# Two projection phases: the order of the first loads, of the first product, and the place of the zero-margin stores

## The edit

The weights of the first unit are loaded by the sync queue, right behind the first token tile and the norm row and ahead of tiles 1 and 2, with semaphores of their own; GpSimd issues only the later units. ScalarE takes a square root of a constant at once, before the first tile is there. The first unit's rounding and splitting are done in two halves, with the first tile's between them. TensorE does the first product before it transposes the second tile. The two zero stores of a block are issued behind the store of that block's first piece.

```diff
@@ gpsimd
+            nc.gpsimd.memset(eps[:], NORM_EPS).then_inc(s_eps, 1)
             nc.gpsimd.memset(zero[:], 0.0).then_inc(s_zero, 1)
-            nc.gpsimd.memset(eps[:], NORM_EPS)
...
-            for u, (c, n) in enumerate(units):
+            for u in range(1, n_units):
                 for i, r, ks in parts(u):
...
+                    pool.wait_ge(s_ws, r - RAW + 1)
+                    load_raw(pool, u, i, r)
@@ sync
             sp.dma_start(norm_sb, norm_row).then_inc(s_norm, 16)
+            for i, r, ks in parts(0):
+                load_raw(sp, 0, i, r)
             for t in range(1, XB):
                 load_x(t)
...
-            for b in range(ch_blocks):
-                sp.dma_start(ch_out[:, b, 0:FRONT], zero[:, 0:FRONT]).then_inc(s_zst, 16)
-                sp.dma_start(ch_out[:, b, FRONT + SEQ + NS:], zero[:]).then_inc(s_zst, 16)
...
                 sp.dma_start(dst, stage[j][:, 0:w]).then_inc(s_st[j], 16)
+                if what[0] != "tok" and what[2] == 0:
+                    sp.dma_start(ch_out[:, b, 0:FRONT], zero[:, 0:FRONT]).then_inc(s_zst, 16)
+                    sp.dma_start(ch_out[:, b, FRONT + SEQ + NS:], zero[:]).then_inc(s_zst, 16)
@@ scalar
-            act.wait_ge(s_id, 1)
+            act.wait_ge(s_eps, 1)
+            A(stat[0][:, 3:4], eps[:], ACT.Sqrt)
             root(0)
-            round_weights(0)
+            round_weights(0, slice(0, 2))
             round_x(0)
+            round_weights(0, slice(2, PARTS))
             root(1)
             round_weights(1)
@@ vector
             scale_x(0)
-            split_weights(0)
+            split_weights(0, slice(0, 2))
             split_x(0)
+            split_weights(0, slice(2, PARTS))
             scale_x(1)
             split_weights(1)
@@ tensor
             transpose_tile(0)
-            for n, (u, what) in ORDER:
+            product(0, *ORDER[0][1])
+            transpose_tile(1)
+            for n, (u, what) in ORDER[1:]:
                 if u == 0 and what[1] + 1 < NT:
                     transpose_tile(what[1] + 1)
                 product(n, u, what)
```

More of the change, by code:

```diff
@@ L113, in project_phase @@
         tanh = [flat[:, j * 512:j * 512 + CHN] for j in range(2)]
+        s_w0 = [sem(f"first_raw{j}_loaded") for j in range(RAW)]
         s_w = [sem(f"raw{j}_loaded") for j in range(RAW)]
@@ L133, in project_phase @@
         s_id = sem("ident_ready")
+        s_eps = sem("eps_ready")
         s_zero = sem("zeros_ready")
@@ L183, in width, with loaded, load_raw @@
             return units[u][1] if what[0] == "tok" else CHN
+        def loaded(r):
+            return (s_w0[r], 16) if r < RAW else (s_w[r % RAW], 16 * (r // RAW))
+        def load_raw(eng, u, i, r):
+            c, n = units[u]
+            at = KD * c + i * HK * n
+            eng.dma_start(raw[r % RAW][:, :, 0:n], w_in[:, at:at + HK * n].rearrange("p (k n) -> p k n", k=HK)).then_inc(loaded(r)[0], 16)
         @block.gpsimd
         def _(pool):
+            nc.gpsimd.memset(eps[:], NORM_EPS).then_inc(s_eps, 1)
             nc.gpsimd.memset(zero[:], 0.0).then_inc(s_zero, 1)
-            nc.gpsimd.memset(eps[:], NORM_EPS)
             nc.gpsimd.memset(ident[:], 0.0)
@@ L272, in round_x, with round_weights @@
                 A(xnT_hi[:, :, t * P:(t + 1) * P].bitcast(F32R), turned[:], ACT.Copy).then_inc(s_xh, 1)
-            def round_weights(u):
+            def round_weights(u, which=slice(0, PARTS)):
                 if u >= BUFS:
@@ L277, in round_weights @@
                 n = units[u][1]
-                for i, r, ks in parts(u):
-                    act.wait_ge(s_w[r % RAW], 16 * (r // RAW + 1))
+                for i, r, ks in parts(u)[which]:
+                    act.wait_ge(*loaded(r))
                     A(w_hi[u % BUFS][:, ks, 0:n].bitcast(F32R), raw[r % RAW][:, :, 0:n], ACT.Copy).then_inc(s_wh, 1)
@@ L363, in split_x, with split_weights @@
                                         ALU.subtract).then_inc(s_xs, 1)
-            def split_weights(u):
+            def split_weights(u, which=slice(0, PARTS)):
                 n = units[u][1]
-                for i, r, ks in parts(u):
+                for i, r, ks in parts(u)[which]:
                     dve.wait_ge(s_wh, r + 1)
```

## The program it belongs to

```python
def rmsnorm(x, w):
    xf = x.astype(jnp.float32)
    return xf * lax.rsqrt(jnp.mean(xf * xf, -1, keepdims=True) + NORM_EPS) * w.astype(jnp.float32)

# even layer:  D_MODEL = 1024, 2048 prompt tokens and 8 x 8 sample tokens
p = jnp.einsum('bld,de->ble', rmsnorm(h, norm_w), w_in).astype(jnp.float32)
# ... retention and RWKV-7 heads on p, token shift on SHIFT_W of its channels
# odd layer
p = jnp.einsum('bld,de->ble', rmsnorm(h, norm_w), w_in).astype(jnp.float32)
qkv, z, b_raw, a_raw = jnp.split(p, [...], axis=-1)
xp = jnp.concatenate([s_conv.astype(jnp.float32), qkv], axis=1)
qkv = jax.nn.silu(sum(xp[:, j:j + L] * conv_w[j] for j in range(GDN_CONV)))
# ... gated DeltaNet heads
```

## Baseline

| What | Value |
|---|---|
| time before, median of 3 | 3197.33 us (3196.75 to 3203.38) |
| the profiled execution, its own time | 3214.98 us |
| its span in the trace | 3213.2 us |
| PE busy | 3022.5 us, 94% |
| DVE busy | 1860.8 us, 58% |
| ACT busy | 1032.3 us, 32% |
| granted TensorE clock, mean | 0.954 |
| odd projection, first and last tile transposed | 1621.8 and 1739.3 us |
| PE idle in 1650 to 1662 us, 1662 to 1748 us | 0.66 us, 0 us |

### One profiled run, no edit

The page is one execution under the profiler, slowest core; times in us unless marked ns, Lnnn a source line. Parts: engine busy times, 40 slices in busy tenths (PEclk is TensorE's granted clock), DMA queues, the critical chain, the costliest instruction groups (busy, mean ns, idle before and its releaser), DMA issues. The chain is left out here.

```text
span 3213.2 us, 89229 instructions
## 1 busy us (share of the span) xinstructions
PE 3022.5 (94%) x38684; PEld 2754.9 (86%) x38684; DVE 1860.8 (58%) x3858; ACT 1032.3 (32%) x2333; POOL 546.5 (17%) x543
## 2 busy tenths in 40 slices
PE   8999999994999999999969999999995899999997
PEld 8999999993888888887769999999995788888885
DVE  4311222325677777776444166667765777677776
ACT  4211111113343334432166122222223344334441
POOL 0000000002333333332300000000002221112221
PEclk9999999995899999999779999999997999999998
DMA  5321221115233333333353122122114222222232
GB/s 163 100 72 60 73 71 63 66 48 174 61 119 107 117 116 122 105 117 110 121 157 115 60 68 76 61 72 74 61 47 140 66 80 78 74 68 81 81 107 105
DMA packets 219941, 293.73 MB, mean 91 GB/s; under 512 B 31904, under 2 KB 163104, under 8 KB 219552
## 3 DMA queue, kind: packets, MB, share of 16 engines
q1 hardware_dynamic: 209760, 255.97, 25.0%
q0 software_dynamic: 9792, 32.06, 3.2%
HBM read 192.32 MB, written 95.64 MB: 90 GB/s over the span
## 5 line engine op out<-in xcount | busy, mean ns | idle before, releaser
L350 DVE SCALAR_TENSOR_TENSOR po_stage<-po_work,po_cw,po_stage 128x424 f32<-128x424 f32 (+1 forms) x360 | 232.1, 645 | 27.6 <-issue 0.9
L462 PE MATMUL po_ps<-po_xnT_hi,po_w_hi 128*128 128x424 f32 x960 | 205.0, 355 | 0.0
L462 PE MATMUL po_ps<-po_xnT_hi,po_w_lo 128*128 128x424 f32 x960 | 204.4, 355 | 0.0
L462 PE MATMUL po_ps<-po_xnT_lo,po_w_hi 128*128 128x424 f32 x960 | 204.1, 354 | 0.0
L259 ACT ACTIVATE po_work<-po_ps 128x424 f32<-128x424 f32 (+1 forms) x120 | 61.7, 515 | 408.2 <-PE po_ps L462 408.2
L462 PEld LDWEIGHTS po_ps<-po_xnT_hi,po_w_hi 128*128 128x128 f32 x960 | 180.2, 188 | 5.2
L462 PEld LDWEIGHTS po_ps<-po_xnT_hi,po_w_lo 128*128 128x128 f32 x960 | 180.4, 188 | 4.5
L462 PEld LDWEIGHTS po_ps<-po_xnT_lo,po_w_hi 128*128 128x128 f32 x960 | 180.2, 188 | 4.6
L462 PE MATMUL pe_ps<-pe_w_hi,pe_xnT_hi 128*128 128x256 f32 x1088 | 154.5, 285 | 0.7 <-issue 0.7
L462 PE MATMUL pe_ps<-pe_w_hi,pe_xnT_lo 128*128 128x256 f32 x1088 | 152.7, 283 | 0.0
L462 PE MATMUL pe_ps<-pe_w_lo,pe_xnT_hi 128*128 128x256 f32 x1088 | 152.7, 283 | 0.0
(11 more groups left out here) (447 smaller groups left out, 7290.4 us busy)
## 6 DMA issues: line engine op xcount, KB each, us to landing
me_ring<-scratch_w_lo SPq DMA_DIRECT2D x68, 512.0 KB, 3.9
mo_c<-scratch_ch_o SPq DMA_DIRECT2D x51, 512.0 KB, 3.7
scratch_ch_o<-po_stage SPq DMA_DIRECT2D x96, 212.0 KB, 1.9
scratch_tok_e<-pe_stage SPq DMA_DIRECT2D x136, 128.0 KB, 1.9
pe_raw<-in_w_in_e POOLq DMA_DIRECT2D x56, 256.0 KB, 4.2
me_xs<-scratch_ch_e SPq DMA_DIRECT2D x17, 768.0 KB, 6.5
po_raw<-in_w_in_o POOLq DMA_DIRECT2D x48, 256.0 KB, 3.8
scratch_ch_e<-pe_stage SPq DMA_DIRECT2D x52, 212.0 KB, 1.9
```

Source lines behind the costliest of these rows:

```text
L350: return nc.vector.scalar_tensor_tensor(out=o, in0=a, scalar=s, in1=b, op0=op0, op1=op1)
L462: last = nc.tensor.matmul(out, left.bitcast(F32R), right.bitcast(F32R), start=(i == 0 and k == 0), stop=(i == 2 and k == KD - 1))
```

## Timing with the edit

Change in run time: -0.44%.

| | before | changed |
|---|---|---|
| first timing, median | 3200.01 us (6 runs, 3196.75 to 3206.46) | 3185.04 us (6 runs, 3182.97 to 3190.07) |
| ratio, 95% interval | | 0.9956 (0.9943 to 0.9968) |
| second timing, median | 3200.51 us (19 runs) | 3188.01 us (10 runs) |
| ratio, 95% interval | | 0.9959 (0.9939 to 0.9979) |
| profiled execution, its own time | 3214.98 us | 3190.07 us |

The change makes the kernel faster by 0.44%, which is 14.1 us of 3200 (10 to 18 us by the interval). The second timing gives 0.41%, 13.1 us (7 to 20 us). The two spans differ by 24.9 us, more than the medians do, because the profiled execution of before was a long one; so the traces are compared phase by phase, each from its own start. The ratios and their intervals are those on record; a ratio is not the quotient of the two medians, and the two can differ by some us.

A forecast was written before the change was run, and what follows sets the result against it. TensorE was taken to bound both projections once under way; 8 us from the odd projection's wait and clock plus 1.5 us from the openings made 9.5 us, so 3188 us, from 3181 to 3194.

The forecast's parts named there:

- The step on the wait and the clock: Odd projection, fourth token tile: TensorE's 6.4 us wait goes, with 1.7 us of slow work behind it, about 8 us.
- The step on the opening: Opening of both projections: first product some 4 us earlier, mostly lost by the third tile; together 1.5 us.
- The table load: Opening, first tile's path: one table load of 1.28 us and the other's wait leave it.
- The way to the other side: Channel stages: zero stores delay results' stores, 37 blocks lose 0.9 us each, 33 us, giving 3221 us; slower, chance 0.05.

## Looking back

### Why the prediction was right

**The main cause.** In the kernel before, the odd projection's sync queue issued 48 small zero stores, 25.3 us in all (0.53 us from one start to the next), ahead of the fourth token tile's load. That load went out 28.4 us into the phase, and TensorE stood idle for 6.34 us. With the stores moved behind each channel block's first piece the load goes out at 8.9 us, the wait is gone, and the odd projection, from its first load to its last matmul, takes 782.0 us where it took 791.3 (781.9 against 791.4 in a second pair of traces). With that part of the change alone it took 783.65 us, 7.7 us less than before. With the new opening alone it took 792.3 us, 1 us more. With the stores issued by GpSimd, from 12.9 to 38.4 us into the phase, it took 783.4 us: the in-order place of the stores cost the time, their traffic did not.

**The step on the wait and the clock, about 8 us.** The prediction added 6.4 us of idle time (the row has 6.34) and 1.7 us of matmuls that run slowly behind it, and both parts came out. It took the whole wait for a matter of the queue, though 1.28 us of it was a table load of ScalarE between the late tile's square and its root; the wait went whole all the same, for the tile was ready early. From the third tile's transposes to the fifth's the kernel before needed 21.4 us (21.0 in its second trace) and the changed one 13.3: 8.1 and 7.7 us. The profile of before has 0.83 of full clock in the 12 us behind the wait (1650 to 1662 us) and 1.00 from 1662 us on; after the change it has 1.00 around the fourth tile's transposes, and the matmuls behind them run at the short times at once. The Trainium skill, in "TensorE: Matmul & The Clock Gate", section "What's actually happening", says that the array is throttled by default and that activity releases it. The traces agree, with 1.82 us to the next start for eight matmuls after the wait and 0.96 us for later ones.

**The step on the opening, 1.5 us in both projections.** The prediction held that the first product would start some 4 us sooner, and that nearly all of it would be lost, since one product instead of two now covers the third tile's rounding, root and scaling. The first product did start 4.5 us sooner in the even projection and 4.2 us sooner in the odd one (12.35 us into the phase against 16.57). The wait that it forecast, 4.2 us of work behind 2.9 us of product, came out as 1.2 us ahead of the third tile's transposes in each. What it left out is that all matmuls of the first product now run slowly: that product takes 5.28 us where it took 3.51 in the even projection, and 5.36 us where it took 4.48 in the odd one. The even projection was given about 1.2 us; its third tile came 0.2 us sooner in the first pair of traces and 1.1 us in the second, and its last matmul starts 0.1 to 1.0 us sooner. The odd one was given 0 to 1 us, and its third tile came 1.0 to 1.6 us sooner. So the total of 1.5 us holds with the unpriced slow product against it, which is in part luck. With the second tile transposed first again the wait went, the odd projection took 781.6 us and the even one ended 0.6 to 1.2 us sooner still: product first is not where the gain is. No run parts the early weights from the early table load.

**The table load.** Taken early, it leaves the path: ScalarE's square root of a constant loads it before the first tile is there. In the odd projection the first tile's transposes begin 6.8 us into the phase and no longer 8.2, which is one load of 1.28 us and a little. In the even one, where two loads stood in that path, they begin at 7.8 us and no longer 10.2. The Trainium skill, in "ScalarE: Activation LUTs", section "What ACT_TABLE_LOAD costs", gives about 1283 ns measured for the load itself; the traces agree with 1.28 us for each. It adds a drain, about 2.66 us in all for a change of table; the trace of before has no such drain, for the root starts 1.35 us after the sums are read (6.74 to 8.09 us).

**The way to the other side.** The zero stores might have held up the results' stores in the channel stages, for 33 us. They did not. From the first to the last channel product's first group TensorE needs 551.9 us before and after, and in the even projection's channel stage 297.4 us before and after. The rows are matmuls of before, then of the changed kernel, then one of the changed kernel's two zero stores of a block, each with least, median and greatest duration in ns and the start of the first and the last:

```profile
L462 PE MATMUL po_ps<-po_xnT_hi,po_w_hi x960: 348/356/360, 1849.9 to 2401.8; 128*128 128x424 f32 x192
```

```profile
L476 PE MATMUL po_ps<-po_xnT_hi,po_w_hi x960: 348/356/360, 1832.6 to 2384.5; 128*128 128x424 f32 x192
```

```profile
L240 SPq DMA_DIRECT2D scratch_ch_o<-po_zero x24: 432/433/577, 1846.1 to 2378.2; - x24
```

**The sum.** 9.5 us were predicted, 3188 us, counted from the 3197.33 us of the first three runs of before. Beside the changed kernel, before took 3200.01 us, so that the same saving would have given 3190.5 us; that the measured 3185.04 us lies only 3 us from the forecast is in part the lower starting point. The two projections give 9.3 to 9.6 us (odd) and 0.1 to 1.0 us (even), 9.4 to 10.6 together. The whole kernel gained 14.1 us by its first timing (10 to 18) and 13.1 us by the second (7 to 20), so some 3 to 5 us more than the traced stretches explain, though the interval of the second timing holds 9.4 to 10.6 us as well, and that of the first begins at 10.2 us. Those 3 to 5 us would have to lie in the mixing phases, which no line of the change touches. There one and the same kernel before differs by 18.4 us between two traces, and the two kernels' second traces agree to 0.2 us. Whether the change shortens the mixing at all stays open; variation of this size is enough to make the difference, and no run shows a mechanism.

### What to carry to other kernels

An in-order issuing queue is a resource with a length: count the issues that stand ahead of the first load that a loop needs, at what each takes of the queue (0.53 us here), and move those that nobody waits for behind the loads that somebody waits for. A wait of TensorE can cost more than its idle time, here 1.7 us on top of 6.3, for the work behind it runs at the lower clock first; the new wait of 1.2 us cost under 0.1 us on top. An earlier first product is worth only what reaches the next engine's step: here 4 us at the first product were 0.2 to 1.6 us two tiles on. And where a kernel's untouched phases vary by more than the change is worth, measure the phase that it touches from its own start.

### What the runs showed of the hardware

The length of the untouched mixing phases differs from execution to execution, by 18.4 us between two traces of the same kernel, with nearly the same busy time on DVE, ACT and POOL, and on TensorE 6.5 us more busy time in each of the two phases where the granted clock was lower (0.91 against 0.92, 0.94 against 0.95).

The moment at which the clock rises in the opening varies also. With the same opening, the first product of the even projection started at 13.29, 13.14 and 13.07 us in three traces and its third group took 1.71, 1.61 and 1.08 us to the next start, so that the second tile's transposes started at 18.57, 18.33 and 17.73 us. From the start of that third group to the second product it is 2.86, 2.40 and 1.98 us, and the even projection's last matmul starts at 724.2, 723.6 and 723.0 us.

Not every wait brings the lower clock. Behind the wait of 6.34 us the transposes take 1.62 us to the next start; behind the changed kernel's wait of 1.22 us they take 0.85 us, where those without a wait take 0.79, and the granted clock from 1628 to 1634 us is 1.00.

The 48 small stores issued from GpSimd's queue, 0.54 us each, ran beside the tile loads: TensorE waited for no tile from the third on, and its wait for the second, 5.02 us, was within what the kernel before had (4.77 and 5.65 us in its two traces).
